# The last gate row of an adaLN layer: its product with c moved from the mixer stage to beside the FFN

## What was changed

The list of late vectors loses index 5, so the last key group has no late products, no loads for them and no sum. In stage_output the eight w_ada tiles of that vector are loaded in four pairs behind the panels GATE0 + 4, + 9, + 11 and + 13 into two buffers that share memory with act_hi's rows from 12 on (ScalarE waits for the last product there). VectorE multiplies two tiles, each in two halves of 512 columns, at the end of each of the pairs of panels 1 to 4. TensorE sums over partitions behind the first down panel's products, into the two banks that the FFN has left, and VectorE adds the sums into the gate row before the last residual.

```diff
--- before.py
+++ after.py
@@ -101,7 +101,7 @@
         self.raw_in, self.raw1_in = k.sem("o_raw_in0"), k.sem("o_raw_in1")
 
     def at(self, name, shape, dt, kb):
-        return self.k.nc.alloc_sbuf_tensor_at(name, shape, dt, offset=self.base + kb * 1024)
+        return self.k.nc.alloc_sbuf_tensor_at(name, shape, dt, offset=self.base + int(kb * 1024))
 
 
 def wide(job):
@@ -239,12 +239,12 @@
             if kind == "b" and s == (1 if g < NG // 2 else 0):
                 extra[at[u] - 1].append(("mk", u))
 
-        self.LATE = [3, 4, 2, 5]
+        self.LATE = [3, 4, 2]
         NLATE = DT * len(self.LATE)
         self.late_sum_at = {}
         loads[base[0] + 7].append(("late0", 0))
         loads[base[3]].append(("gate_bias", 0))
-        for v, first in enumerate((base[0] + 11, base[1] + 7, base[2] + 10, base[3] + 4)):
+        for v, first in enumerate((base[0] + 11, base[1] + 7, base[2] + 10)):
             for i in range(DT):
                 n = v * DT + i
                 extra[first + i].append(("lp", n))
@@ -1429,8 +1429,11 @@
                    (3, 3, at("wo_hi3", [P, 3, D], F32R, 152), at("wo_lo3", [P, 3, D], F32R, 181)),
                    (6, 2, at("wo_hi6", [P, 2, D], F32R, 104), at("wo_lo6", [P, 2, D], F32R, 164))]
         READY = len(ahead.wo_hi)
+        late_in = [at(f"late_in{s}", [P, D], F32, 164 + 4 * s) for s in range(2)]
+        late = [at(f"late_half{s}", [P, HW], F32, kb) for s, kb in enumerate((62, 196))]
+        LATE_FROM = 12
         xn = y
-        ssq, root, inv = (at("o_" + n, [P, 2 * NT], F32, 196 + s) for s, n in enumerate(("ssq", "root", "inv")))
+        ssq, root, inv = (at("o_" + n, [P, 2 * NT], F32, 198 + s / 16) for s, n in enumerate(("ssq", "root", "inv")))
         bank = k.banks("o_bank", NBANK, st)
         tp = k.banks("o_tp", 2, st)
 
@@ -1441,9 +1444,11 @@
         w_lo = k.sem("o_w_lo_ready")
         w_lo_pool = k.sem("o_w_lo_pool")
         BY_POOL = (NM, NM + 1)
+        late_loaded = k.sems("o_late_in", 2)
+        LATE_AT = {GATE0 + 4: 0, GATE0 + 9: 2, GATE0 + 11: 4, GATE0 + 13: 6}
         names = ("y_sq_dve", "y_root", "y_inv", "y_scaled", "tp", "t_hi", "t_lo", "mix", "mixed", "x1",
                  "x_sq", "x_root", "x_inv", "xn", "h_tmp", "ffn", "silu", "gated", "act_hi", "act_lo", "down", "scaled", "x2",
-                 "f_sq", "f_root", "f_inv", "out")
+                 "f_sq", "f_root", "f_inv", "out", "late_acc", "late_total", "late_row")
         S_ = {n: k.sem("o_" + n) for n in names}
         saved = k.sem("o_saved")
         wo, wg, wd = (d[n].rearrange("o (t p) n -> p (o t) n", p=P) for n in ("w_out", "w_gate_up", "w_down"))
@@ -1507,6 +1512,12 @@
 
                         sp.wait_ge(S_["mix"], 2 * NT)
                         sp.dma_start(g_fin[:, :], d["g_final"].partition_broadcast(P)).then_inc(g_in, 16)
+                    if n in LATE_AT:
+                        for t in range(LATE_AT[n], LATE_AT[n] + 2):
+                            if t >= 2:
+                                sp.wait_ge(S_["late_acc"], 2 * (t - 1))
+                            sp.dma_start(late_in[t % 2][:, :], d["w_ada"].rearrange("o (p t) n -> p (o t) n", t=DT)[:, t, 5 * D:6 * D])\
+                              .then_inc(late_loaded[t % 2], 16)
                 for i in range(NT):
                     sp.wait_ge(S_["out"], i + 1)
                     sp.dma_start(d["out"][i * P:(i + 1) * P, :], xn[:, i, :]).then_inc(saved, 16)
@@ -1613,6 +1624,11 @@
                         for b in range(ffn[-1][1] // P):
                             act_t(NF - 1, b)
                 last.then_inc(w_used, 1)
+                pe.wait_ge(S_["late_acc"], 2 * DT)
+                for half in range(2):
+                    bank_read(max(m for m in range(len(products)) if m % NBANK == 2 * NT + half))
+                    nc.tensor.matmul(bank[2 * NT + half][:, :], k.ones[:, :], late[half][:, :], start=True, stop=True)\
+                      .then_inc(S_["late_total"], 1)
                 for n in range(DOWN0 + 1, NP - 2):
                     for i in range(NT):
                         last = row_products(n, i)
@@ -1702,6 +1718,8 @@
                     t = c // P + b
                     if b < w // P:
                         act.wait_ge(S_["tp"], TA + t + 1)
+                        if t >= LATE_FROM:
+                            act.wait_ge(S_["late_acc"], 2 * DT)
                         nc.scalar.activation(act_hi[:, t, :], tp[(TA + t) % 2][:, 0:OWN], ACT.Copy).then_inc(S_["act_hi"], 1)
 
                 for j, (c, w) in enumerate(ffn):
@@ -1805,6 +1823,18 @@
                         residual(i + 1, gate_row[0], S_["mix"], S_["mixed"], S_["x1"])
                     split(NM + 2 + i)
 
+                def late_rows(t):
+
+                    dve.wait_ge(late_loaded[t % 2], (t // 2 + 1) * 16)
+                    for half in range(2):
+                        piece = late_in[t % 2][:, half * HW:(half + 1) * HW]
+                        if t == 0:
+                            nc.vector.tensor_scalar(late[half][:, :], piece, k.c_act[:, 0:1], None, ALU.mult).then_inc(S_["late_acc"], 1)
+                        else:
+                            dve.wait_ge(S_["late_acc"], 2 * t - 1 + half)
+                            nc.vector.scalar_tensor_tensor(late[half][:, :], piece, k.c_act[:, t:t + 1], late[half][:, :], ALU.mult, ALU.add)\
+                              .then_inc(S_["late_acc"], 1)
+
                 def act_low(j, b):
                     c, w = ffn[j]
                     t = c // P + b
@@ -1827,9 +1857,17 @@
                         nc.vector.tensor_tensor(gated[j % 2][:, i, 0:w], bank[m % NBANK][:, 0:w], gated[j % 2][:, i, 0:w],
                                                 ALU.mult).then_inc(S_["gated"], 1)
                     split(GATE0 + 2 * j + 4)
+                    if 1 <= j <= DT // 2:
+                        late_rows(2 * (j - 1))
+                        late_rows(2 * (j - 1) + 1)
                 for b in range(FW // P):
                     act_low(NF - 1, b)
                 split(NP)
+                for half in range(2):
+                    row = gate_row[1][:, half * HW:(half + 1) * HW]
+                    dve.wait_ge(S_["late_total"], half + 1)
+                    nc.vector.tensor_tensor(row, bank[2 * NT + half][:, :], row, ALU.add).then_inc(S_["late_row"], 1)
+                dve.wait_ge(S_["late_row"], 2)
                 dve.wait_ge(g_in, 16)
                 for i in range(NT):
                     residual(i, gate_row[1], S_["down"], S_["scaled"], S_["x2"])
```

## The computation

```python
c_act = jax.nn.silu(c)                                   # (1, 1024)
mod = c_act @ w_ada[l] + b_ada[l]                        # (1, 1024) @ (1024, 6144)
shift_a, scale_a, gate_a, shift_f, scale_f, gate_f = [m[:, None, :] for m in jnp.split(mod, 6, axis=-1)]

h = rms_norm(x, g_norm_mix[l]) * (1.0 + scale_a) + shift_a
proj = h @ w_in[l]
# ... two head groups (sliding window with sinks; forgetting attention over all earlier keys)
y = jnp.concatenate([rms_norm(ya, g_grp_a[l]), rms_norm(yb, g_grp_b[l])], axis=-1)
x = x + gate_a * (y @ w_out[l])

h = rms_norm(x, g_norm_ffn[l]) * (1.0 + scale_f) + shift_f
g, u = jnp.split(h @ w_gate_up[l], 2, axis=-1)
x = x + gate_f * ((jax.nn.silu(g) * u) @ w_down[l])      # gate_f is used only here
return rms_norm(x, g_final)
```

## The kernel as it stood

| what | value |
|---|---|
| time, median of 3 | 686.22 us (685.58 to 688.25) |
| profiled execution, its own time | 686.8 us |
| its span (core 4, the slowest; all cores 673.1 to 685.0) | 685.0 us |
| PE busy | 595.2 us (87%) |
| DVE busy | 403.6 us (59%) |
| ACT busy | 322.6 us (47%) |
| DMA, share of 16 engines | 54.6% on the main queue, 124.79 MB |
| landing of a 1.5 MB panel of w_gate_up; of a 512 KB tile of w_ada | 7.7 us; 7.4 us |
| core 4, 400 to 420 us: PE busy, granted clock, DMA share | 15.11 us of 20, 0.83, 0.89 |
| core 4, 520 to 560 us (FFN): PE busy, granted clock, DMA share | 40.00 us of 40, 1.00, 0.56 |
| core 4, 640 to 685 us: PE busy, granted clock, DMA share | 37.22 us of 45, 0.97, 0.09 |

### Its profile

The page is one execution under the profiler, slowest core; times in us unless marked ns, Lnnn a source line. Parts: engine busy times, 40 slices in busy tenths (PEclk is TensorE's granted clock), DMA queues, the critical chain, the costliest instruction groups (busy, mean ns, idle before and its releaser), DMA issues. The chain is left out here.

```text
span 685.0 us, 10105 instructions; the slowest of 8 cores (673.1 to 685.0 us)
## 1 busy us (share of the span) xinstructions
PE 595.2 (87%) x3717; PEld 537.7 (78%) x3717; DVE 403.6 (59%) x831; ACT 322.6 (47%) x602; POOL 242.5 (35%) x173
## 2 busy tenths in 40 slices
PE   1548876997998999999998988788799999999995
PEld 1448866987887897988987876667699999998884
DVE  0884479753673468765766654866645555456324
ACT  4026585694772466646445233545424444453311
POOL 3005243247984875657384552405200000000000
PEclk9759786999998999999999998979999999999999
DMA  8988952718488294535454394047645552467301
GB/s 246 329 264 230 331 171 73 298 41 302 171 272 256 60 289 158 197 116 189 127 194 156 114 301 155 0 136 263 216 161 180 177 189 88 161 214 274 125 1 61
DMA packets 46694, 124.79 MB, mean 182 GB/s; under 512 B 3710, under 2 KB 23606, under 8 KB 45494
## 3 DMA queue, kind: packets, MB, share of 16 engines
q1 hardware_dynamic: 46646, 124.15, 54.6%
HBM read 123.02 MB, written 1.11 MB: 181 GB/s over the span
## 5 line engine op out<-in xcount | busy, mean ns | idle before, releaser
L642 POOL TENSOR_TENSOR w_lo<-w_raw,w_hi 128x512 fp32r<-128x512 f32 (+1 forms) x84 | 118.2, 1435 | 182.4 <-ACT w_hi L920 182.4
L85 PE MATMUL p_acc<-h_halves,w_hi 128*128 128x256 f32 (+1 forms) x232 | 84.6, 365 | 8.3 <-DVE v_b L1344 5.0
L85 PE MATMUL p_acc<-w_hi,h_halves 128*128 128x264 f32 (+2 forms) x272 | 82.2, 302 | 8.5 <-DVE q_b L1341 4.7
L85 PE MATMUL o_bank<-o_hi,in_t_hi 128*128 128x384 f32 (+1 forms) x256 | 84.9, 332 | 4.6 <-DVE in_t_lo L1790 4.6
L1745 DVE TENSOR_TENSOR o_lo<-o_raw,o_hi 128x3072 fp32r<-128x3072 f32 (+2 forms) x22 | 67.4, 3064 | 36.1 <-ACT o_hi L1651 36.1
L86 PE MATMUL o_bank<-o_lo,in_t_hi 128*128 128x384 f32 (+1 forms) x256 | 83.1, 325 | 0.0
L87 PE MATMUL o_bank<-o_hi,in_t_lo 128*128 128x384 f32 (+1 forms) x256 | 83.1, 325 | 0.0
L86 PE MATMUL p_acc<-h_halves,w_hi 128*128 128x256 f32 (+1 forms) x232 | 80.5, 347 | 0.0
L87 PE MATMUL p_acc<-h_halves,w_lo 128*128 128x256 f32 (+1 forms) x232 | 80.2, 346 | 0.0
L86 PE MATMUL p_acc<-w_lo,h_halves 128*128 128x264 f32 (+2 forms) x272 | 79.0, 290 | 0.0
L87 PE MATMUL p_acc<-w_hi,h_halves 128*128 128x264 f32 (+2 forms) x272 | 78.7, 289 | 0.0
(11 more groups left out here) (200 smaller groups left out, 1314.9 us busy)
## 6 DMA issues: line engine op xcount, KB each, us to landing
o_raw<-in_w_gate_up SPq DMA_DIRECT2D x12, 1536.0 KB, 7.7
w_raw<-in_w_pan SPq DMA_DIRECT2D x34, 512.0 KB, 5.6
tokens<-in_w_ada SPq DMA_DIRECT2D x32, 512.0 KB, 7.4
bias<-nf_rows SPq DMA_DIRECT2D x24, 512.0 KB, 7.9
o_raw<-in_w_down SPq DMA_DIRECT2D x7, 1536.0 KB, 8.2
x_half<-in_x_half SPq DMA_DIRECT2D x9, 1024.0 KB, 8.0
ada<-in_w_ada SPq DMA_DIRECT2D x16, 512.0 KB, 14.3
tokens<-in_x_tok SPq DMA_DIRECT2D x16, 512.0 KB, 9.0
```

The lines of the kernel that those rows point to most:

```text
L85: nc.tensor.matmul(out, a_hi, b_hi, start=first, stop=False)
L642: last = nc.gpsimd.tensor_tensor(w_lo[:, slot, rows, 0:w], raw_part(n)[:, rows, :], f32(w_hi[:, slot, rows, 0:w]), ALU.subtract)
```

## On the chip

The edit saved 0.66% of the run time.

The changed kernel takes 681.93 us (median; 680.93 to 682.90) where the kernel before takes 686.22 (685.58 to 688.25). The ratio is 0.9934 with an interval of 0.9906 to 0.9961: 0.66% faster, 4.3 us. The profiled execution took 680.97 us; its slowest core is core 2 with a span of 679.0 us, and the eight spans run from 666.1 to 679.0.

The account below looks back on a forecast made before the run. The prediction took TensorE to bound the kernel before and after the change. It summed -4.5 - 1 + 0.8 to -4.7 us and forecast 681.6 us, range 678.5 to 685.0.

Parts of the forecast that it names:

- what the products block: Last key group: products ahead of the v_b evictions in VectorE's order stop TensorE, 4.47 us on the slowest core.
- The stop's length: Last key group: TensorE's whole 4.47 us wait for the v_b eviction was expected to go on the slowest core.
- The clock behind the stop: Behind TensorE's stop in the last key group: the lower clock may return about 1 us.
- The FFN: Products and tiles moved beside the FFN fit in VectorE's idle time; the last pair's act_hi wait may cost 0.5 us.
- The down products: The sum's matmuls, 1.88 us, only move in front of the down products and cancel, perhaps with a little back.
- the 0.8: Cost term in the prediction's sum, +0.8 us; the prediction does not itemize it.
- The rival of the prediction: FFN: late tiles stop TensorE 2 to 3 us in each of three pairs, about 690 us; slower had chance 0.07.

Follow-up runs that it names:

- the first experiments: Kernel before with products and tiles out (0.9924), tiles out (0.9972), products cut to one column (0.9948); changed kernel with the last gate row's product gone everywhere (0.9891).
- the eight kernels: The kernel before, the changed kernel (0.9934) and six test kernels with products, tiles or sum removed, cut or moved, at 0.9890 to 0.9972 of before.

## Review

### Why the prediction was right in the time and short in the cause

The kernel with the change took 681.93 us against 686.22, a ratio of 0.9934 (0.9906 to 0.9961). Predicted were 681.6 us and, with a chance of 0.63, a gain of over 0.5%.

**The main cause.** In the last key group TensorE stood 2.0 to 4.5 us, 3.1 us as a mean over the cores, in front of a panel of keys until VectorE had evicted the last piece of v_b. Two things made that stop, and it took both. The sum over partitions of the late product took two numbers in the rotation of three accumulators, between the two halves of the panel, so that the panel was given the accumulator of the newest v_b in place of one two evictions older. And VectorE reached that eviction late, since products of 1.28 us and waits for their tiles stood ahead of it. The change removed both at once. With the sum alone moved one place later in the plan, and every product and tile kept, the kernel ran at 0.9920 (0.9900 to 0.9941) of the time before, as fast as the whole change within the intervals, and the stop was gone on all cores. With the products alone out and the sum in place it ran at 0.9924 (0.9903 to 0.9945) and the stop was 0.6 us.

**The step that fell short: what the products block.** The prediction read the stop as VectorE's program order alone and counted the sum, a few matmuls that the change takes from the first stage and puts before the down products, as work that only moves and cancels. As time that was nearly so: its matmuls take 1.7 us in the first stage, and the down products grow by 1.76 us. (Leaving the sum out of the first stage gained 2.3 to 2.5 us. Beside its matmuls, TensorE stood 8.0 us with the sum and 7.4 without in the last 18 to 21 us of that stage; why is open.) As a cause it was missed: from the last mask load to the second stage the kernel before took 60.84 us, 53.57 with the sum left out and all products kept, and 53.30 with the products gone as well. So moving the products beside the FFN bought at most 0.3 us of the 7.4 that the change gains there, once the sum is out of the way.

**The stop's length.** Predicted to go whole, 4.47 us on the slowest core. It did, but as a mean over the cores it was 3.1 us. With the tiles' loads taken out and the products kept, 2.0 us stayed on every core; with the products out too, 0.6 us; with the loads kept and the products cut to one column, 1.3 us as a mean. So the products made 1.5 to 1.9 us of it, late tiles 0.7 to 1.1, and 0.6 us came from the order of the accumulators and VectorE's other work alone.

**The clock behind the stop.** Predicted back: about 1 us. After the stop the matmuls of 512 columns followed each other every 0.43 us, at the lower level of the clock; without a stop, every 0.23 us. The twelve matmuls of the panel's first half took 4.6 us as a mean over the cores before (5.3 on the slowest core) and 2.85 with the change: 1.8 us came back. In 21 us around the panel the granted clock of the slowest core was 0.84 before, and 1.00 on every core with the change. This term was little more than half its size in the sum.

**The FFN.** Predicted to cost up to 0.5 us: it cost nothing, 96.05 us against 96.00. VectorE waited 6.2 us for late tiles on the slowest core and ScalarE 2.67 us for the last product, all inside slack; a product of half a tile took 0.75 us where 0.7 was estimated.

**The down products.** The prediction let the sum's matmuls cancel, since they leave one place and return in another. They do, but not inside one stretch: the end of the first stage gained 7.4 us, and the down products took 54.53 us where they had taken 52.77. With the last gate row's product left out everywhere the kernel ran at 0.9891 (0.9860 to 0.9922) and the down products took 52.76 again. So 1.77 us is the whole price of the work beside the FFN.

**The sum of it.** The prediction's own terms, -4.5 - 1 + 0.8, give 681.5 us and not 681.6, and of the 0.8 only the 0.5 for the FFN has a source. By the marks in the traces 7.4 us less 1.76 is 5.7 us, and the second stage up to the third gated product of the FFN took 0.6 us more than before (66.5 against 65.9 us), which leaves about 5. The mean span of the cores gives the same: 673.6 us over 5 executions with the change, and 678.5 over the 22 before that were made with the first experiments. The medians of the slowest core differ by 4.3, since which core is the slowest, and by how much, varies from one execution to the next. That 681.6 came so close to 681.93 is in part luck: the clock's term was too small by 0.8 us, the stop on the slowest core was 1.3 us above the mean, 0.5 us for the FFN did not come, and the 0.6 us more at the start of the second stage were not foreseen. The rival of the prediction, late tiles that stop TensorE in three pairs of panels, did not come: the waits were there, the longest 3.2 us where up to 6 was feared, and TensorE did not feel them.

### What to carry to other kernels

When an engine waits for an eviction whose data it doesn't read, ask which buffer it is waiting for, and by what number it got it. A small job placed between the opening and the closing of a long one shifts the rotation, and the long one then waited here for the newest eviction; moving that small job, a sum over partitions, by one place gave 0.8%, without moving any other work. The Trainium skill, Perfetto Trace Analysis, Matmuls, says that independent matmul groups should rotate through different PSUM banks so that the evacuation of one overlaps the next; the traces agree and add that the distance in the rotation counts, since waiting for the newest eviction stopped TensorE 2.0 to 4.5 us and waiting for the one two older did not stop it. And a test that removes a suspect and makes the stop vanish doesn't show it to be the only cause: take away the other half by itself.

### What the runs showed of the hardware that I had not expected

At the start of the second stage VectorE multiplies 128x1024 float32 by a column twice. On the slowest core of the changed kernel this took 5.80 us the first time and 0.75 us the second. The long one ran beside GpSimd's subtraction of two 128x3072 tiles. VectorE and GpSimd, their timelines, and then the durations of each (min, median, max in ns) and who waited:

```profile
464.39 5.80 DVE L1816 TENSOR_SCALAR y<-x,o_inv 128x1024 f32<-128x1024 f32 x1
```

```profile
462.88 13.93 POOL L1752 TENSOR_TENSOR o_lo<-o_raw,o_hi 128x3072 fp32r<-128x3072 f32 x2 [30.16 <-ACT o_hi L1667]
```

```profile
L1752 POOL TENSOR_TENSOR o_lo<-o_raw,o_hi x2: 6762/6988/7215, 462.9 to 469.6; 128x3072 fp32r<-128x3072 f32 x2
```

```profile
L1816 DVE TENSOR_SCALAR y<-x,o_inv x2: 752/3275/5798, 464.4 to 479.4; 128x1024 f32<-128x1024 f32 x2
...
  PE o_tp L1533: 3.8, 1
```

The multiplication began at 464.39, 1.5 us after GpSimd's first subtraction, and ended at 470.19; that subtraction, begun at 462.88 and 6.8 to 7.2 us long, ended at about 470. TensorE waited 3.8 us for it. In the kernel before, the slowest core's multiplication took 3.97 us beside the same subtraction. The Trainium skill, SBUF — State Buffer, Who interferes with whom, says that VectorE in a two-port mode and GpSimd share a pair of ports, that "Whoever issues first gets the shared pair for the whole instruction", and that the other one is blocked meanwhile. The trace agrees: GpSimd was first, and the long multiplication ends with its subtraction. The other cores and kernels bear it out: on all 64 cores of the eight kernels the first multiplication, 0.75 to 5.80 us long, ended within 0.7 us behind the first of the two subtractions. The stretch from the start of the second stage to the third gated product of the FFN goes with it (correlation 0.91): it takes 63.2 to 70.9 us, and 61.3 to 65.2 once the multiplication's time is taken off. As a mean over the cores the multiplication took 3.2 us before and 3.9 with the change, about the 0.6 us by which that stretch grew. So this collision goes with most of the cores' spread there, though no run took it away to show it as the cause.
